# Memory keys and values by split products, convolution taps moved between heads, and the output projection begun on its attention half

### What is the reference?

```python
for l in range(2):
    # hybrid mixer
    proj = x @ w_in + b_in
    y_att = mla_group(...)              # 8 heads, chunk-causal softmax attention -> 512 channels
    h = a * sigmoid(g)                  # two 512-channel parts of proj
    h = causal depthwise conv(h, 31 taps) + bias
    y_conv = silu(layer_norm(h))        # -> 512 channels
    x = layer_norm(ALPHA * x + concat([y_att, y_conv]) @ w_o)
    # memory cross attention
    q = x @ w_q                         # 4 heads of 256
    k, v = split(mem @ w_kv)            # mem 256 x 1024, w_kv 1024 x 2048
    x = layer_norm(ALPHA * x + softmax(q k^T / 16) v @ w_o2)
    x = layer_norm(ALPHA * x + swiglu(x))
```

### What was edited?

Four things are changed, in both layers.

1. Memory key tiles 1 to 7 and the first two value tiles (8 and 9) become split products of three fp32r matmuls for each contraction tile. For this ACT copies the high part of the memory and of 11 weight parts, and DVE subtracts the low parts. Tile 0 and tiles 10 to 12 stay plain.
2. DVE runs 10 convolution taps where it ran 13 ahead of the heads, none between the maxima of heads 0 and 1, and two more at the end of each head from head 1 on; the rest lies between the low parts of the memory weights. The row sums across of heads 2, 4 and 6 come ahead of the modulation rows.
3. The sums of the convolution's norm come after memory tiles 8, 9 and 10 (before: 5, 7 and 8).
4. The output projection's first four tiles run their attention half (4 of 8 contraction tiles) first, and then their convolution half; their banks change order.

```diff
-                    if n < 8:
+                    if 1 <= n < 8:
+                        pe.wait_ge(mem_lo.sem, mem_lo.at(l, n + 1))
+                        parts = mem_part(n)[1:]
+                        mm = split_product(bank, lambda i, k: parts[i][:, k], lambda i, k: mem_x[i][:, k, :], KT, lambda k: None, MEM)
+                    elif n < 8:
                         mm = product(bank, lambda k: wkv[:, k, (n % 4) * P:(n % 4 + 1) * P], lambda k: memT[:, k, :], width=MEM)
+                    elif n < 10:
+                        t = n % 2
+                        mm = split_product(bank, lambda i, k: mem_x[i][:, k, t * P:(t + 1) * P],
+                                           lambda i, k: (mem_v_hi, mem_w_lo[2])[i][:, k, :], KT,
+                                           lambda k: pe.wait_ge(mem_lo.sem, mem_lo.at(l, 8 + k // 2 + 1)))
...
+                    if h % 2 == 0 and h:
+                        sums_across(h // 2)
                     if 1 <= h < RING_MODS[l]:
                         modulation_rows(h)
...
-                    if h % 2 == 0:
-                        sums_across(h // 2)
+                    if h == 0:
+                        sums_across(0)
...
-                    if n == 5:
+                    if n == 8:
                         conv_sum()
-                    if n == 7:
+                    if n == 9:
                         conv_variance()
-                    if n == 8:
+                    if n == 10:
                         pe.wait_ge(cmul.sem, cmul.at(l, 1))
                         spread(5, std[:, 2 * P:3 * P]).then_inc(cvar.sem, 1)
...
-                residual(0, N_MO, m_split, lambda k: part_ready(pe, m_part, l, k))
+                for t in range(4):
+                    if t % 2 == 0:
+                        pe.wait_ge(f_lo.sem, f_lo.at(l, N_MO + t // 2 + 1))
...
+                    mixed_half(t, range(KT // 2))
+                for t in range(4):
+                    mixed_half(t, range(KT // 2, KT)).then_inc(res_mm.sem, 1)
+                    if t == 1:
+                        shift(0)
+                residual(0, N_MO, m_split, None, range(4, KT))
...
+                def memory_high(i):
...
+                    raw_w, hi, _ = mem_part(i)
+                    A1(hi, raw_w, ACT.Copy).then_inc(mem_hi.sem, 1)
...
+                    if h == HEADS - 2:
+                        act.wait_ge(sc_mm.sem, sc_mm.at(l, ST * HEADS))
+                        for i in range(1, 3):
+                            memory_high(i)
                     turned_probs(h, (2,))
...
+                    if h == HEADS - 3:
+                        act.wait_ge(up_mm.sem, up_mm.at(l, 16))
+                        A1(mem_x[0], memT, ACT.Copy).then_inc(mem_hi.sem, 1)
...
-                convolve(13)
+                convolve(10)
...
+                def memory_low(i):
+
+                    dve.wait_ge(mem_hi.sem, mem_hi.at(l, i + 1))
+                    raw_w, hi, lo = mem_part(i)
+                    V.tensor_tensor(lo, raw_w, hi.bitcast(F32), ALU.subtract).then_inc(mem_lo.sem, 1)
...
-                        if h or t:
+                        if h >= 2:
                             convolve(1)
+                    if h:
+                        convolve(2)
...
                 pair_out(HEADS // 2 - 2)
                 reciprocal(HEADS - 1)
-                convolve((CT * TAPS - sum(taps_done)) // 2)
+                memory_x_low()
+                for i in range(1, 4):
+                    memory_low(i)
                 pair_out(HEADS // 2 - 1)
+                for i in range(4, 12):
+                    memory_low(i)
+                    convolve(1)
                 convolve(CT * TAPS - sum(taps_done))
...
-                split_half(0, m_part, mixT, m_split)
                 dve.wait_ge(cstat_mm.sem, cstat_mm.at(l, 1))
                 for t in range(CT):
                     centred(t)
+                dve.wait_ge(xkv_mm.sem, xkv_mm.at(l, 10))
+                split_half(0, m_part, mixT, m_split)
+                low(N_MO)
...
                 split_half(1, m_part, mixT, m_split)
-                low(N_MO)
                 low(N_MO + 1)
```

More of the change, by code:

```diff
@@ L88 @@
 MIX_SPLIT = 2 * (CT - 1) + 4
+MEM_SPLIT = 12
 HALF = FT // 2
@@ L339, in mix_w, with mem_part @@
             return hi, mix_w_lo[c][:, :, cols]
+        mem_x = [nc.alloc_sbuf_tensor_at(f"memory_{part}", [P, KT, MEM], F32R, offset=arena_at + 4 * lo).ap()
+                 for part, lo in (("hi", 0), ("lo", 12 * S))]
+        mem_k_hi = [nc.alloc_sbuf_tensor_at(f"memory_k{j}_hi", [P, 4, KT, P], F32R, offset=arena_at + 4 * lo).ap()
+                    for j, lo in enumerate((4 * S, -KT * S))]
+        mem_v_hi = nc.alloc_sbuf_tensor_at("memory_v_hi", [P, KT, 512], F32R, offset=arena_at + 4 * 4 * S).ap()
+        mem_w_lo = [nc.alloc_sbuf_tensor_at(f"memory_w{j}_lo", [P, KT, 512], F32R, offset=ring_at + 4 * ((C_XKV + j) % NSLOT) * SLOT).ap()
+                    for j in range(3)]
+        def mem_part(i):
+            if i < 2 * 4:
+                cols = slice(i % 4 * P, (i % 4 + 1) * P)
+                return w(C_XKV + i // 4, 0, KT, 512)[:, :, cols], mem_k_hi[i // 4][:, i % 4], mem_w_lo[i // 4][:, :, cols]
+            ks = slice(2 * (i - 8), 2 * (i - 8) + 2)
+            return w(C_XKV + 2, 0, KT, 512)[:, ks], mem_v_hi[:, ks], mem_w_lo[2][:, ks]
         kr_raw = probsT[:, 0, :]
@@ L436, in build @@
         raw_in = [sem(f"split_chunk{i}_in") for i in range(2)]
-        mw_hi, mw_lo = signal("split_weights_hi", MIX_SPLIT + SPLIT_CHUNKS), signal("split_weights_lo", MIX_SPLIT + SPLIT_CHUNKS)
-        f_hi, f_lo = mw_hi.after(MIX_SPLIT), mw_lo.after(MIX_SPLIT)
+        mw_hi, mw_lo = [signal(f"split_weights_{part}", MIX_SPLIT + MEM_SPLIT + SPLIT_CHUNKS) for part in ("hi", "lo")]
+        mem_hi, mem_lo = mw_hi.after(MIX_SPLIT), mw_lo.after(MIX_SPLIT)
+        f_hi, f_lo = mw_hi.after(MIX_SPLIT + MEM_SPLIT), mw_lo.after(MIX_SPLIT + MEM_SPLIT)
         b3w_hi, b3w_lo = mw_hi, mw_lo
@@ L889, in xo_bank, with res_bank @@
             return (4, 5, 0, 1)[n % 4]
+        def res_bank(i, t):
+            return ((4, 6, 7, 5), (6, 7, 4, 5), (6, 7, 0, 1))[i][t % 4]
         def norm_banks(i):
@@ L1256, in first_four, with split_product @@
                     part(range(2, 4), range(KT // 2, KT))
-                def split_product(bank, weights, rhs, n, need):
+                def split_product(bank, weights, rhs, n, need, width=S):
                     for k in range(n):
@@ L1262, in split_product @@
                         for wp, rp in ((0, 0), (0, 1), (1, 0)):
-                            mm = pe.matmul(bank[:, :], weights(wp, k), rhs(rp, k), start=(k == 0 and wp == rp),
+                            mm = pe.matmul(bank[:, 0:width], weights(wp, k), rhs(rp, k), start=(k == 0 and wp == rp),
                                            stop=(k == n - 1 and wp == 1))
@@ L1275, in split_tile, with residual @@
                                          lambda i, k: rhs[i][:, k, :], KT, ready if t == 0 else lambda k: None)
-                def residual(i, n0, rhs, ready):
-                    for t in range(KT):
+                def residual(i, n0, rhs, ready, tiles=range(KT)):
+                    for t in tiles:
                         if t >= 4:
                             pe.wait_ge(z_ok.sem, z_ok.at(l, i * KT + t - 3))
-                        split_tile(ps[(6, 7, 4, 5)[t % 4]], n0, t, rhs, ready).then_inc(res_mm.sem, 1)
+                        split_tile(ps[res_bank(i, t)], n0, t, rhs, ready).then_inc(res_mm.sem, 1)
                         if t == 1:
@@ L1556, in _, with mixed_half @@
                         give_back(1)
-                    if n == 5:
+                    if n == 8:
                         conv_sum()
-                    if n == 7:
+                    if n == 9:
                         conv_variance()
-                    if n == 8:
+                    if n == 10:
                         pe.wait_ge(cmul.sem, cmul.at(l, 1))
                         spread(5, std[:, 2 * P:3 * P]).then_inc(cvar.sem, 1)
-                pe.wait_ge(pv_ev.sem, pv_ev.at(l, HEADS // 2))
-                pe.wait_ge(mod_in.sem, mod_in.at(l, RING_MODS[l]))
-                pe.wait_ge(xkv_ev.sem, xkv_ev.at(l, 12))
-                residual(0, N_MO, m_split, lambda k: part_ready(pe, m_part, l, k))
+                def mixed_half(t, ks):
+                    n = N_MO + t // 2
+                    for k in ks:
+                        if t == 0:
+                            part_ready(pe, m_part, l, k)
+                        for wp, rp in ((0, 0), (0, 1), (1, 0)):
+                            mm = pe.matmul(ps[res_bank(0, t)][:, :], w_cols(n, wp, k * 2 * P + (t % 2) * P), m_split[rp][:, k, :],
+                                           start=(k == 0 and wp == rp), stop=(k == KT - 1 and wp == 1))
+                            if k == 0 and wp == rp:
+                                say_spent(mm)
+                    return mm
```

(57 more changed lines are left out.)

### What does the profiler show before the change?

One profiled execution on the slowest core, in us unless ns is written; L12 is line 12 of the kernel. 1 busy time (PEld: TensorE's weight loads), 2 busy tenths in 40 slices (PEclk: granted clock), 3 DMA queues, 4 the chain that ended last, 5 costly groups with the idle time before them and its releaser, 6 DMA issues.

```text
span 2465.5 us, 35670 instructions
## 1 busy us (share of the span) xinstructions
PE 2408.1 (98%) x15406; PEld 1717.3 (70%) x15406; DVE 1245.4 (51%) x1826; ACT 792.9 (32%) x1284; POOL 173.6 (7%) x117
## 2 busy tenths in 40 slices
PE   9999999999999999999999999999999999999998
PEld 6566877888887757687788888787899754444332
DVE  6983746433336896455633434687566431112222
ACT  4452434212224343353422322526332431111111
POOL 0000000000000000000000000190344010000000
PEclk9999999999999999999999999999999989999999
DMA  4342222323334233322332332311100279999998
GB/s 171 98 172 102 71 101 69 94 86 104 103 110 140 65 136 138 103 69 86 103 97 82 105 95 83 96 70 69 37 3 3 112 303 426 427 427 427 427 427 341
DMA packets 248820, 380.70 MB, mean 154 GB/s; under 512 B 21946, under 2 KB 187095, under 8 KB 224983
## 3 DMA queue, kind: packets, MB, share of 16 engines
q1 hardware_dynamic: 248316, 378.31, 41.8%
q10 hardware_dynamic: 346, 0.11, 0.0%
HBM read 376.28 MB, written 2.10 MB: 153 GB/s over the span
## 4 chain that ended last, share of the span: by engine, by line
PE 86%; DVE 7%; DMA 4%; ACT 2%; issue 1%; SPq 0%; DVEq 0%; ACTq 0%
PE banks L1263 40%; PE banks L2242 11%; PE banks L1197 4%; PE banks L1752 4%; PE banks L1896 4%; PE banks L1246 2%; DVE arena L3352 2%; DMA ring<-in_w_gate 2%; PE banks L2088 2%; PE banks L1617 1%; PE banks L1250 1%; PE banks L1591 1%; DMA arena<-in_w_gate 1%; PE banks L2226 1%; PE banks L2188 1%
## 5 line engine op out<-in xcount | busy, mean ns | idle before, releaser
L2612 ACT ACTIVATE w_hi<-ring 128x2048 fp32r<-128x2048 f32 (+1 forms) x100 | 174.6, 1746 | 423.9 <-PE banks L1263 423.9
L1263 PE MATMUL banks<-ffn_x_hi,w_hi 128*128 128x512 f32 x640 | 249.0, 389 | 0.0
L1263 PE MATMUL banks<-ffn_x_lo,w_hi 128*128 128x512 f32 x640 | 249.0, 389 | 0.0
L1263 PE MATMUL banks<-ffn_x_hi,w_lo 128*128 128x512 f32 x640 | 249.0, 389 | 0.0
L3211 DVE TENSOR_TENSOR w_lo<-ring,w_hi 128x2048 fp32r<-128x2048 f32 (+1 forms) x96 | 198.6, 2069 | 76.6 <-ACT w_hi L2612 75.4
L3352 DVE SCALAR_TENSOR_TENSOR arena<-arena,taps 128x512 f32<-128x512 f32 x240 | 175.0, 772 | 1.1
L3572 DVE TENSOR_TENSOR squares<-gates,banks 128x512 f32<-128x512 f32 x44 | 30.3, 688 | 275.5 <-PE banks L1263 262.3
L1263 PE MATMUL banks<-ffn_hidden_hi,w_hi 128*128 128x512 f32 x352 | 138.4, 393 | 0.0
L1263 PEld LDWEIGHTS banks<-ffn_x_lo,w_hi 128*128 128x128 f32 x640 | 120.1, 188 | 25.1
L1263 PEld LDWEIGHTS banks<-ffn_x_hi,w_lo 128*128 128x128 f32 x640 | 120.1, 188 | 24.9
L1263 PEld LDWEIGHTS banks<-ffn_x_hi,w_hi 128*128 128x128 f32 x640 | 120.1, 188 | 24.8
(11 more groups left out here) (571 smaller groups left out, 4693.8 us busy)
## 6 DMA issues: line engine op xcount, KB each, us to landing
ring<-in_ffn_w_in SPq DMA_DIRECT2D x88, 512.0 KB, 4.7
arena<-in_w_gate SPq DMA_DIRECT2D x28, 1024.0 KB, 20.3
arena<-in_w_up SPq DMA_DIRECT2D x28, 1024.0 KB, 20.7
ring<-in_w_gate SPq DMA_DIRECT2D x27, 1024.0 KB, 21.5
ring<-in_w_up SPq DMA_DIRECT2D x27, 1024.0 KB, 20.8
ring<-in_w_down SPq DMA_DIRECT2D x24, 1024.0 KB, 16.8
arena<-in_w_down SPq DMA_DIRECT2D x24, 1024.0 KB, 19.6
ring<-in_w_mod SPq DMA_DIRECT2D x18, 1024.0 KB, 6.7
```

The source lines that it names most:

```text
L1263: mm = pe.matmul(bank[:, :], weights(wp, k), rhs(rp, k), start=(k == 0 and wp == rp), stop=(k == n - 1 and wp == 1))
L2612: nc.scalar.activation(hi[:, 0:m], raw[n % 2][:, 0:m], ACT.Copy).then_inc(f_hi.sem, 1)
```

### How fast was the old version?

| | before |
|---|---|
| time, median of 3 runs | 2466.85 us (2466.54 to 2467.28) |
| the profiled execution's own time | 2467.34 us |
| its span in the trace | 2465.5 us |
| PE busy | 2408.1 us (98%) |
| DVE busy | 1245.4 us (51%) |
| ACT busy | 792.9 us (32%) |
| chain that ended last | PE 86%, DVE 7%, DMA 4%, ACT 2%, issue 1% |
| granted TensorE clock, mean | 0.996 |

### What was predicted before the run?

PE was taken to bound the kernel, waiting only between the heads. Per layer 3.2 (value tiles) + 4 (key tiles) + 4 (waits removed) - 2 (new waits) = 9.2 us, twice 18 us: 2449 us, range 2438 to 2464.

### What happened to the run time?

Run time went up by 0.6%.

The changed kernel takes 2481.65 us (median of 4 runs, 2479.94 to 2482.42), the kernel before 2466.69 us beside it: a ratio of 1.006 with a 95% interval of 1.0043 to 1.0077. It is 15 us slower. Its profiled execution took 2481.93 us.

The account below looks back on a forecast made before the run.

Parts of the forecast that it names:

- The rival that weight loads of 0.19 us pace the matmuls of 256 columns: Memory key tiles: loads of 0.188 us make a tile 4.5 us, not 3.5; 7 us lost per layer; slower overall had 0.15.
- waits removed: about 4 us a layer: Between the heads: taps taken out of heads 0 and 1 and earlier row sums return about 4 us a layer.
- the last maxima would come no earlier: Later heads: seven more taps of 0.77 us leave DVE hardly any room, which limits the 4 us gain.
- I allow 2 us: Per layer, for waits on added DVE and ACT work: memory's low part, transposed copy in head 5, second projection weight chunk.
- A transposed copy's wait for ACT in head 5: In the heads: a transposed copy waits for ACT, one of three waits sharing the 2 us allowed per layer.
- the strongest way to the other side: Whole kernel about 2480 us: 7 us lost per layer on key tiles, plus waits; slower overall had 0.15.
- no gain between the heads: Part of the 2480 us case: the 4 us a layer forecast from moved taps and row sums does not come.
- 3 us of new waits: Part of the 2480 us case: new waits of 3 us, where the main forecast allowed 2 us per layer.

### Why was the prediction wrong?

Forecast were 2449 us, 18 us faster. Measured were 2481.65 us against 2466.69, 15 us slower. The main cause is two new waits of TensorE in front of work that was ready, with work at half clock behind some of them. In the heads it waited 8.5 us a layer, before 1.0, at the row sums, which were moved ahead of other work although the reciprocals that they need came hardly sooner; the last of these, which DVE now makes behind more convolution taps, came 3.5 us later. At the third tile of the output projection it waited 5.3 us a layer for the low part of the second weight chunk. Putting the row sums of heads 2, 4 and 6 back behind the modulation rows and making this low part before, not after, the split of the convolution half took the time to 2452.9 us, 0.58% under the kernel before. The first move alone gave 2468.4 us, the second alone 2467.7: 13 and 14 us off the changed kernel.

- **The split products were sized right.** Forecast were 2.9 us a key tile and 5.4 a value tile, 7.2 us saved a layer. Measured were 2.9 and 5.5, and the memory stage shrank from 54.7 to 46.8 us a layer (7.9, with a gap of 0.6 in front of the projection that went too). The rival that weight loads of 0.19 us pace the matmuls of 256 columns is out: they follow each other every 0.12 us.
- **The step that failed first was "waits removed: about 4 us a layer" from the taps and the earlier row sums.** The waits for exponentials did go, from 2.8 to 0.2 us. But the forecast counted the sums' move as a gain without asking what releases them: the reciprocals of both heads of a pair, of which DVE makes the second only behind row maxima of the head two further on, and the last behind everything that it does in the heads. In layer 0 the sums waited 8.5 us instead of 1.0: in head 2 with the modulation rows ready behind them, in head 6 with memory tile 0, and in heads 0 and 4 because TensorE, without its waits for exponentials, got there sooner than DVE. The heads ended 7.6 us later instead of 4 earlier. The forecast even said that the last maxima would come no earlier, and did not carry that to the sums.
- **Neither move between the heads costs much by itself; together they do.** With both put back the heads of layer 0 end at 184.4 us. With the taps alone moved they end 0.9 to 1.3 us later; with the sums alone early 2.8 us later, of which 1.7 are a stretch at half clock that the kernel before does not have behind the same waits; with both 6.3 us later. From the changed kernel, putting the sums back gave 13.3 us of the program and putting the taps back 9.8. With the sums put back and the chunk early, the kernel takes 2452.9 us with the taps moved and 2454.8 with the taps of the kernel before, which the runs do not tell apart.
- **The second was the size of the new waits, "I allow 2 us".** It named the wait of the third projection tile for its weight chunk but gave it a part of 2 us. Measured were 5.3 us a layer: DVE made the chunk's low part only after the split of the convolution half, and that waited for a silu which stands in ACT's order behind the copy of memory tile 11 and a table load of 1.3 us. The other part was missing: behind the wait 15 matmuls of layer 0 took 6.4 us instead of 3.4, at a granted clock of 0.50. Making the chunk's low part early brought back both, 14 us of the program; twice the two numbers would be 16.6, and in layer 1 the slow stretch cost less, about 1.7 us. A transposed copy's wait for ACT in head 5, which the forecast also named, came to 0.9 us.
- **The clock was left out altogether.** In the kernel before no window from 115 to 430 us was below 1.00; in the changed one three stretches of layer 0 ran at half, behind waits of 1.87, 2.83 and 5.33 us, and cost about 5.7 us. The forecast priced a wait at its length; these three cost about half as much again or more. Other waits of 1.88, 2.47 and 2.83 us in the same execution had no fall behind them, so the runs give no price for a single wait.
- **That 2480 us, the time of the strongest way to the other side, nearly came out is luck.** It rested on weight loads that pace the matmuls, 7 us lost a layer, and nothing of that happened. Beside it stood "no gain between the heads" and 3 us of new waits: the right kind of loss, but 7.6 us in the heads and 9.0 behind the projection's start are far more.

The sum by these numbers, in layer 0: +7.6 in the heads, -7.9 in the memory stage, +9.0 behind the projection's start, 8.7 in all; 16.0 us after both layers, of which 14.6 are left at the end of the span.

### What carries over to other kernels?

Before an operation is moved ahead in an engine's order, look up what releases it and when that comes: where it is ready no earlier, the move only puts the work that stood before it behind the wait. Check this again for every other move that delays the releaser; here two moves that cost little alone cost 6.3 us a layer together. A stage cut short by cheaper arithmetic needs its next inputs sooner, so follow each of them back through the other engines' orders; here one subtraction, placed behind an activation that it did not need, took the whole gain of the stage. And a wait in front of TensorE is to be priced with the slow stretch that may follow it.

### What did the runs show of the hardware?

- The granted clock takes two levels in these traces, 1.00 (2.4 GHz) and 0.50 (1.2 GHz). In layer 0 of the changed kernel it fell after TensorE had stood idle for 5.33, 2.83 and 1.87 us and rose again a few us into the work that followed. The length of a wait alone did not decide. In layer 0 the wait of 2.47 us in head 2 had no fall behind it and that of 1.87 in head 4 had one; in layer 1 that of 2.46 in head 2 had one, and those of 1.88 and 2.83 in heads 4 and 6 had none. With the taps put back, the clock was at half from about 131 to 138 us behind waits of at most 1.03 us, where the kernel before, with the same waits, ran at full clock. The Trainium skill (TensorE: Matmul & The Clock Gate, "What's actually happening") describes this as a clock gate with a half and a full level that activity releases; the trace agrees on the two levels.
- Split matmuls of 256 columns follow each other every 0.120 us (19.9 us for 165 steps through seven tiles), though each has its own weight load with a record of 0.19 us: the records of loads overlap, and their length is not their pace. The Trainium skill (TensorE: Matmul & The Clock Gate, "LDWEIGHTS (loading the stationary operand)") sizes a load by its columns over 1.2 GHz, which is an estimate of 0.107 us for 128 columns; the spacing here is above that, and the record far above.
